# Token blocks on GpSimd's queue, keys transposed by DMA, the gate's sum on GpSimd

### Which function is being tuned?

```python
shift, scale, gate = jnp.split(jax.nn.silu(c) @ w_ada[l] + b_ada[l], 3, axis=-1)
shift_c, scale_c, gate_c = jnp.split(jax.nn.silu(c_ctx) @ w_ada[l] + b_ada[l], 3, axis=-1)
h = rmsnorm(x, norm_w[l]) * (1.0 + scale[:, None]) + shift[:, None]
hc = rmsnorm(xc, norm_w[l]) * (1.0 + scale_c) + shift_c
p = h @ w_in[l]                                   # 4096 x 1024 @ 1024 x 9216
pc = hc @ w_in[l, :, :HG_COLS]                    # 256 context tokens
...
oc, s_f, s_b = bidir_scan(qc, kcf, kcb, vc, gcf, gcb, s0, s0)   # S_t = diag(f_t) S_{t-1} + k_t v_t^T
o, _, _ = bidir_scan(q, kf, kb, v, gf, gb, s_f, s_b)
y_hg = hgrn_out(o, p[..., 4 * HG_WIDTH:HG_COLS], hg_onorm_w[l], x.dtype)
y_cv = conv_branch(p[..., HG_COLS:], conv_w[l], grid=True)
y = jnp.concatenate([y_hg, y_cv], axis=-1) @ w_out[l]
x = x + gate[:, None] * y
return rmsnorm(x, final_norm_w)
```

### Which lines change?

- Token block 0 of stage P stays on SyncE's queue, its four tiles now between the adaLN weights. All later blocks are loaded by GpSimd's queue, in fixed job slots (`load_at`). A block's squares and norm are moved one job further ahead of its transposes, and the transposes themselves one job later; the last block gets buffers that are free earlier.
- The keys of a job are transposed by a DMA on SyncE's queue from SBUF to SBUF, in place of four transposes on TensorE and a copy out of PSUM on VectorE. The PSUM bank that this frees goes to the values of stage P (two banks in turn), and stage C's ring of projection banks gets a fifth one.
- The adaLN gate, before 16 float matmuls in slots 1 to 3 of stage C with a broadcast operand, is now summed over the 8 weight pieces on GpSimd, one piece in each of slots 1 to 8; two float matmuls with ones in slot 10 sum over partitions.
- The second-direction weights `wzb` come in two halves, one of them in a buffer that stage P no longer needs; small constants of stage C have a semaphore of their own; `gate_bc`'s memory serves stage P first.

```diff
@@ -94,17 +94,23 @@
...
         junk = sb(stP, "junk", [128, D], BF16)
-        khat = [sb(stP, f"khat{i}", [128, 512], BF16) for i in range(3)]
+        khat = [sb(stP, f"khat{i}", [128, 512], BF16) for i in range(2)]
         kts = [sb(stP, f"kts{i}", [128, 4, 128], BF16) for i in range(2)]
-        vt2 = sb(stP, "vt2", [128, 4, 128], BF16)
+        gb16 = gate_bc[:].bitcast(BF16)
+        vt2 = gb16[:, 0:512].rearrange("p (a b) -> p a b", b=128)
+        khat.append(gb16[:, 512:1024])
+        kts.append(gb16[:, 1024:1536].rearrange("p (a b) -> p a b", b=128))
         carry = sb(stP, "carry", [128, NH])
...
         ones512 = W[:, 3076:3332].bitcast(BF16)
-        vt = [W[:, 3332 + 256 * i:3588 + 256 * i].bitcast(BF16).rearrange("p (a b) -> p a b", b=128) for i in range(2)] + [vt2[:]]
-        wzb = W[:, 4 * D:8 * D].bitcast(BF16).rearrange("p (h j c) -> p h j c", h=NH, j=KD)
+        vt = [W[:, 3332 + 256 * i:3588 + 256 * i].bitcast(BF16).rearrange("p (a b) -> p a b", b=128) for i in range(2)] + [vt2]
+        wzb_sb = [W[:, 6 * D:8 * D].bitcast(BF16), hTp[0][:].rearrange("p j t -> p (j t)")]
+        wzb = [w.rearrange("p (h j c) -> p h j c", h=4, j=KD) for w in wzb_sb]
...
@@ -116,20 +122,20 @@
...
         set_of = {0: [0, 1, 2, 3], 1: [4, 5, 6, 7], 2: [8, 9, 10, 11], 3: [0, 1, 2, 3], 4: [4, 5, 6, 7], 5: [8, 9, 10, 11],
-                  6: [0, 1, 2, 3], 7: [4, 5], 8: [6, 7, 0, 1]}
+                  6: [0, 1, 2, 3], 7: [4, 5], 8: [6, 7, 8, 9]}
         home = [set_of[p][i] for p in range(NPREP) for i in range(prep_tiles[p])]
...
-        nth_at = [home[:xi + 1].count(home[xi]) for xi in range(NT)]
+        nth_at = [1 if xi < 4 else home[4:xi + 1].count(home[xi]) for xi in range(NT)]
         last_at = [max([prep_of[y] for y in range(xi) if home[y] == home[xi]], default=-1) for xi in range(NT)]
-        xT_at = {p: 2 + 4 * (p - 1) if p < 8 else 28 for p in range(1, NPREP)}
-        sq_at = {}
-        for p in range(1, NPREP):
-            sq_at[p] = [xT_at[p] - 3 + i // 2 for i in range(prep_tiles[p])]
-        sq_at[7] = [xT_at[7] - 3] * 2
-        sq_at[8] = [25, 25, 27, 27]
+        xT_at = {p: 3 + 4 * (p - 1) if p < 8 else 29 for p in range(1, NPREP)}
+        xT_per = {p: 2 if p < 7 else 4 if p == 7 else 3 for p in range(1, NPREP)}
+        sq_at = {p: [xT_at[p] - 4 + i // 2 for i in range(prep_tiles[p])] for p in range(1, NPREP)}
+        sq_at[1] = [0, 0, 0, 0]
         rstd_at = {p: max(sq_at[p]) for p in sq_at}
+        load_at = {3: 1, 4: 6, 5: 10, 6: 14, 7: 18, 8: 22}
         ssq = sb(stP, "ssq", [128, NT]); rstd = sb(stP, "rstd", [128, NT])
...
@@ -156,8 +162,7 @@
...
             for p in range(1, NPREP):
-                per = 4 if preps[p][0] == "ctx" else 2
-                out += [(p, j) for j in range(KD) if xT_at[p] + j // per == n]
+                out += [(p, j) for j in range(KD) if xT_at[p] + j // xT_per[p] == n]
             return out
...
@@ -184,6 +189,17 @@
...
+        def load_xt(e, xi):
+            p = prep_of[xi]
+            kind, b = preps[p]
+            xd = {"pre": x_pre, "own": x_own, "ctx": x_ctx}[kind]
+            row = (4 * b + xi - tile0[p]) * 128
+            if last_at[xi] >= 0:
+                e.wait_ge(S["p_xT"], KD * (last_at[xi] + 1))
+            elif home[xi] >= NXT:
+                e.wait_ge(S["p_ada"], KD)
+            e.dma_start(out=homes[home[xi]], in_=xd[row:row + 128, :]).then_inc(S[f"d_y{xi}" if xi < 4 else f"d_x{home[xi]}"], 16)
         def stageP_sp(e):
...
@@ -196,54 +212,39 @@
...
-            def load_xt(xi):
-                p = prep_of[xi]
-                kind, b = preps[p]
-                xd = {"pre": x_pre, "own": x_own, "ctx": x_ctx}[kind]
-                row = (4 * b + xi - tile0[p]) * 128
-                if last_at[xi] >= 0:
-                    e.wait_ge(S["p_xT"], KD * (last_at[xi] + 1))
-                elif home[xi] >= NXT:
-                    e.wait_ge(S["p_ada"], KD)
-                e.dma_start(out=homes[home[xi]], in_=xd[row:row + 128, :]).then_inc(S[f"d_x{home[xi]}"], 16)
             load_ss(0)
...
             load_ss(2)
-            load_xt(0)
             load_ss(3)
+            load_xt(e, 0)
+            load_ss(4)
+            load_xt(e, 1)
+            load_ss(5)
             e.dma_start(out=lbl[:].rearrange("p a b c -> p (a b c)"), in_=lbl_d[:, :]).then_inc(S["d_lbl"], 16)
-            e.dma_start(out=onw[:], in_=onw_d[:, :]).then_inc(S["d_misc"], 16)
-            e.dma_start(out=convw[:].rearrange("p a b -> p (a b)"), in_=convw_d[:, :]).then_inc(S["d_misc"], 16)
             e.dma_start(out=normw[:], in_=normw_d[:, :]).then_inc(S["d_misc"], 16)
             e.dma_start(out=badafm[:], in_=badafm_d[:, :]).then_inc(S["d_misc"], 16)
-            load_xt(1)
-            load_xt(2)
-            load_xt(3)
-            for c in range(4, KD):
-                load_ss(c)
-            e.dma_start(out=gate_bc[:], in_=badag_d[:, :]).then_inc(S["d_gb"], 16)
-            for xi in range(4, NT):
-                load_xt(xi)
-        def job_keysT(e, n):
-            h, d, hT, N, k, own = jobs[n]
-            tb = pb[3][:, :].bitcast(BF16)
-            e.wait_ge(S["v_kh"], n + 1)
-            if n > 0:
-                e.wait_ge(S["v_kt"], n)
-            for i in range(N // 128):
-                tr = e.transpose(out=tb[:, i * 128:(i + 1) * 128], in_=khat[n % 3][:, i * 128:(i + 1) * 128], identity=ident_b[:])
-            tr.then_inc(S["p_kT"], 1)
+            load_xt(e, 2)
+            load_ss(6)
+            load_xt(e, 3)
+            load_ss(7)
+            e.dma_start(out=onw[:], in_=onw_d[:, :]).then_inc(S["d_misc2"], 16)
+            e.dma_start(out=convw[:].rearrange("p a b -> p (a b)"), in_=convw_d[:, :]).then_inc(S["d_misc2"], 16)
+            for n in range(NJ):
+                N = jobs[n][3]
+                e.wait_ge(S["v_kh"], n + 1)
+                if n >= 3:
+                    e.wait_ge(S["p_P"], n - 2)
+                e.dma_start(out=kts[n % 3][:, 0:N // 128, :], in_=khat[n % 3][:, 0:N], transpose=True).then_inc(S[f"d_kP{n % 3}"], 16)
...
             h, d, hT, N, k, own = jobs[n]
-            e.wait_ge(S["v_kt"], n + 1)
+            e.wait_ge(S[f"d_kP{n % 3}"], 16 * (n // 3 + 1))
             e.wait_ge(S["v_v"], vidx(n) + 1)
...
                 closes = i == N // 128 - 1 and k == NBP and h % 4 == 3
-                mm = e.matmul(bank[:, (h % 4) * 128:(h % 4 + 1) * 128], lhsT=kts[n % 2][:, i, :], rhs=vt[vidx(n) % 3][:, i, :],
+                mm = e.matmul(bank[:, (h % 4) * 128:(h % 4 + 1) * 128], lhsT=kts[n % 3][:, i, :], rhs=vt[vidx(n) % 3][:, i, :],
                               start=opens, stop=closes)
...
@@ -294,13 +295,14 @@
...
                     e.wait_ge(S["v_ev"], 4 * NPREP)
-                    e.wait_ge(S["d_zb"], 16)
+                if d == 1 and h % 4 == 0:
+                    e.wait_ge(S[f"d_zb{h // 4}"], 16)
                 if n >= 2:
...
                         e.wait_ge(S["a_ev" if j % 2 == 0 else "v_ev"], j // 2 + 1)
-                    mm = e.matmul(pb[n % 2][:, 0:N], lhsT=wpa[:, h, 0, j, :] if d == 0 else wzb[:, h, j, :], rhs=hT[:, j, 0:N],
+                    mm = e.matmul(pb[n % 2][:, 0:N], lhsT=wpa[:, h, 0, j, :] if d == 0 else wzb[h // 4][:, h % 4, j, :], rhs=hT[:, j, 0:N],
                                   start=(j == 0), stop=(j == KD - 1))
...
@@ -314,15 +316,13 @@
...
                 if own:
-                    if vidx(n) > 0:
-                        e.wait_ge(S["v_v"], vidx(n))
+                    if vidx(n) > 1:
+                        e.wait_ge(S["v_v"], vidx(n) - 1)
                     for i in range(N // 128):
                         for j in range(KD):
-                            mm = e.matmul(pb[2][:, i * 128:(i + 1) * 128], lhsT=hT[:, j, i * 128:(i + 1) * 128],
+                            mm = e.matmul(pb[2 + vidx(n) % 2][:, i * 128:(i + 1) * 128], lhsT=hT[:, j, i * 128:(i + 1) * 128],
                                           rhs=wpa[:, h, 1, j, :], start=(j == 0), stop=(j == KD - 1))
                     mm.then_inc(S["p_v"], 1)
-                if n >= 2:
-                    job_keysT(e, n - 2)
...
@@ -331,7 +331,7 @@
...
                 xi = tile0[p] + i
-                e.wait_ge(S[f"d_x{home[xi]}"], 16 * nth_at[xi])
+                e.wait_ge(S[f"d_y{xi}" if xi < 4 else f"d_x{home[xi]}"], 16 * nth_at[xi])
                 if xi > 0:
...
@@ -358,8 +358,6 @@
...
                 evict(0, j, first[j])
-            for i in range(2):
-                squares(1, i)
             e.wait_ge(S["v_lb"], 2)
...
@@ -392,19 +390,11 @@
...
-            def keys_copy(n):
-                N = jobs[n][3]
-                e.wait_ge(S["p_kT"], n + 1)
-                if n >= 2:
-                    e.wait_ge(S["p_P"], n - 1)
-                e.tensor_copy(out=kts[n % 2][:, 0:N // 128, :],
-                              in_=pb[3][:, :].bitcast(BF16)[:, 0:N].rearrange("p (a b) -> p a b", b=128)).then_inc(S["v_kt"], 1)
             def keys(n):
...
```

(105 more changed lines are left out.)

### What does the profiler show before the change?

The page is one execution under the profiler, slowest core; times in us unless marked ns, Lnnn a source line. Parts: engine busy times, 40 slices in busy tenths (PEclk is TensorE's granted clock), DMA queues, the critical chain, the costliest instruction groups (busy, mean ns, idle before and its releaser), DMA issues.

```text
span 1000.7 us, 22191 instructions; the slowest of 8 cores (995.4 to 1000.7 us)
## 1 busy us (share of the span) xinstructions
PE 932.1 (93%) x6880; PEld 541.1 (54%) x6880; DVE 671.6 (67%) x1188; ACT 555.9 (56%) x920; POOL 400.1 (40%) x549
## 2 busy tenths in 40 slices
PE   6779999979989999999999999999999999799996
PEld 1157777757745545555555555555555555344442
DVE  0046766656865668888888888888888888534533
ACT  1266766673455546666766666666666666312222
POOL 0223222320013236455464555546455464434342
PEclk9889999998999999999999999999999999899999
DMA  8997265390050015216025134043043035624442
GB/s 259 288 238 164 86 134 132 54 169 2 2 173 7 7 22 79 39 22 111 13 36 92 18 61 68 17 65 59 18 70 54 17 65 90 142 85 142 144 148 105
DMA packets 63122, 87.47 MB, mean 87 GB/s; under 512 B 37536, under 2 KB 37536, under 8 KB 62112
## 3 DMA queue, kind: packets, MB, share of 16 engines
q1 hardware_dynamic: 48208, 56.69, 19.6%
q0 software_dynamic: 14800, 29.36, 18.4%
HBM read 98.62 MB, written 8.39 MB: 107 GB/s over the span
## 4 chain that ended last, share of the span: by engine, by line
PE 84%; POOL 4%; ACT 3%; DMA 3%; issue 2%; DVE 2%; SPq 1%; ACTq 0%; DVEq 0%; POOLq 0%
PE pb L639 44%; PE pb L780 11%; PE pb L748 6%; PE pb L321 5%; PE pb L303 4%; PE pb L254 2%; POOL s_xt L479 2%; PE pb L264 2%; DMA s_W<-w_ss 2%; PE pb L668 1%; PE pb L632 1%; DMA s_wpa<-w_pa 1%; ACT s_junk L337 1%; PE pb L657 1%; POOL s_W L479 1%
## 5 line engine op out<-in xcount | busy, mean ns | idle before, releaser
L639 PE MATMUL pb<-s_hT_own,s_wc 128*128 128x512 bf16 x1024 | 238.8, 381 | 1.8 <-DVE s_gate_bc L988 1.8
L639 PE MATMUL pb<-s_hT_own,s_wh 128*128 128x512 bf16 x1024 | 235.8, 379 | 0.0
L639 PEld LDWEIGHTS pb<-s_hT_own,s_wc 128*128 128x128 bf16 x1024 | 98.0, 98 | 109.8 <-issue 6.4
L639 PEld LDWEIGHTS pb<-s_hT_own,s_wh 128*128 128x128 bf16 x1024 | 97.7, 98 | 106.7
L1183 POOL TENSOR_SCALAR s_acc<-s_u,s_convw 128x512 f32<-128x512 f32 x32 | 22.9, 716 | 183.3 <-PE pb L692 170.3
L780 PE MATMUL pb<-s_hT_own,s_ymixT 128*128 128x512 bf16 x384 | 89.5, 382 | 2.0 <-POOL s_ymixT L1140 0.9
L321 PE MATMUL pb<-s_wpa,s_hTp 128*128 128x128 bf16 x1024 | 69.6, 232 | 0.0
L303 PE MATMUL pb<-s_hTp,s_wpa 128*128 128x512 bf16 x256 | 62.3, 387 | 7.2 <-DMA s_wpa<-w_pa 7.1
L1115 POOL TENSOR_SCALAR s_SpF<-s_UF,s_rF 128x128 bf16<-128x128 f32 x120 | 44.7, 373 | 58.4 <-DVE s_UF L926 55.9
L321 PEld LDWEIGHTS pb<-s_wpa,s_hTp 128*128 128x128 bf16 x1024 | 67.1, 105 | 1.2 <-issue 0.6
L748 PEld LDWEIGHTS pb<-s_wh,s_hT_own 128*128 128x128 bf16 x1024 | 60.9, 99 | 11.4 <-issue 4.1
(11 more groups left out here) (159 smaller groups left out, 1871.3 us busy)
## 6 DMA issues: line engine op xcount, KB each, us to landing
s_wh<-w_hd POOLq DMA_DIRECT2D x8, 1280.0 KB, 12.2
s_wc<-w_cv POOLq DMA_DIRECT2D x8, 1024.0 KB, 10.2
s_W<-w_ss SPq DMA_DIRECT2D x7, 1024.0 KB, 16.6
s_xt<-x_pre SPq DMA_DIRECT2D x12, 512.0 KB, 17.3
s_xt<-x_own SPq DMA_DIRECT2D x12, 512.0 KB, 7.8
s_wc<-x_own SPq DMA_DIRECT2D x11, 512.0 KB, 3.7
out<-s_wc SPq DMA_DIRECT2D x11, 512.0 KB, 2.6
s_wpa<-w_pa POOLq DMA_DIRECT2D x8, 512.0 KB, 11.6
```

Of the source, the lines that this page charges most:

```text
L639: mm = e.matmul(bank[:, :], lhsT=w[:, j, :], rhs=hT_own[:, b, j, :], start=(j == 0), stop=(j == KD - 1))
```

### How fast was the old version?

| what | value |
|---|---|
| median of 3 runs | 1003.8 us (1002.1 to 1005.19) |
| profiled execution: time, span of its slowest core | 1001.74 us, 1000.7 us |
| busy share of the span: PE, VectorE, ScalarE, GpSimd | 93%, 67%, 56%, 40% |
| chain that ended last: PE, GpSimd, ScalarE, DMA | 84%, 4%, 3%, 3% |
| 100 to 150 us (stage P): PE, VectorE, ScalarE, GpSimd busy in 50 us | 45.36, 34.68, 34.54, 13.59 us |
| 500 to 800 us (stage C): the same in 300 us | 299.56, 249.37, 202.01, 156.49 us |
| DMA share of 0 to 20, 20 to 40, 40 to 60, 60 to 80, 80 to 100 us | 0.84, 1.01, 0.88, 0.99, 0.73 |
| job 7's first projection starts, on the chain | 98.61 us |
| job 31's first projection starts, on the chain | 241.79 us |
| the four key transposes of one job on the chain | 0.22 us |
| PE's wait at the head of stage C for VectorE (L748 <- L997) | 3.6 us |

### What happened to the run time?

Change in run time: +2.6%.

The changed kernel is slower: the ratio to the kernel before is 1.0265, with a 95% interval of 1.0243 to 1.0288. The median of all six runs is 1039.27 us against 1002.39 us; three of the six had the cores of one die at a lower clock and are left out of the ratio, and the other three took 1028.31 to 1030.23 us. The profiled execution took 1029.8 us, its slowest core 1028.8 us.

What follows compares the result with a forecast made beforehand. PE was taken to bound the kernel, with 84% of the chain that ended last. The terms -22 (token blocks), -8 (keys), -14 (gate), -2 (fifth bank) and +4 (start) sum to -42 us: 962 us, range 944 to 980.

Steps and rivals of the forecast that it cites:

- Keys: Stage P: four transposes a job leave PE, with some waits for their copies; 8 us saved over 48 jobs.
- Gate: Stage C: 14.2 us of float matmuls become two, about 1.8 us, and a 1.8 us wait goes; 14 us saved.
- Token blocks: Stage P, job 7 to job 31: one more job between a block's scale and transposes wins back 22 of 27 us.
- Start: Kernel start, DMA full for 80 us: transfers pause near 50 us, weights of heads 5 to 7 come later; 4 us added.
- The fifth PSUM bank: Start of stage C: it takes perhaps 2 us off PE's 3.6 us wait.
- The strongest way to the other side: GpSimd's queue starves the first eight jobs (15 us); transposes wait behind bulk loads (2 us in 24 jobs each): 1025 us.
- Slower: Whole kernel: the outcome that the change makes it slower, chance 0.05, against 0.92 for faster and 0.03 for within 0.3%.

### Why was the prediction wrong?

The forecast was 962 us, a gain of 42 us; measured was a loss of 2.65%, about 27 us. The main causes are two, and each was seen by undoing it alone. The keys' DMA transposes cost 2.0% (with them back on PE, the ratio to the kernel before is 1.0069 instead of 1.0265), because they stand beside weight and token loads in flight: without the four weight loads PE's waits for them fell from 30.5 to 12.8 us. The gate's sum on GpSimd costs 1.5% (with it back on PE, 1.0114), because its pieces stand in the loop that leads from one slot to the next: five slots took 23.2 us instead of 17.7. With both undone the rest of the change gains 0.9% (0.9908, 0.9884 to 0.9933).

- **Keys, predicted -8 us (four transposes a job leave PE): the step that failed is that a DMA transpose "lands in 2.4 us, within the three jobs that it has".** 2.4 us was the median, and also the shortest, of 64 transposes of stage C before the change; the longest took 14.4 us. In stage P the transposes share the engines with 9.4 MB of weights (HBM reads fell from 98.62 to 89.18 MB with these loads left out) and with the token blocks, and land in up to 16.3 us. PE waited 30.5 us for transposes, 24.2 us of it in the jobs of 512 tokens; the other 6.4 us fell in the short last jobs, of which the prediction had expected no gain.

  PE also lost clock: behind the two longest waits (8.4 and 8.9 us) the granted clock over 32 value matmuls was 0.63 (179.9 to 182.7 us) and 0.52 (209.5 to 212.8 us) of full speed (0.50 is its lower level, 1.2 GHz), and they took 2.82 and 3.38 us instead of 1.80 us at 1.00. With the four weight loads left out, and memsets in their place, the waits fell to 12.8 us and stage P ended 26 us earlier. The profile of before had a row that tells it; its DMA view from 375 to 385 us, where one transpose follows 1.8 us behind a weight load:

```profile
s_wh<-w_hd POOLq DMA_DIRECT2D x1, 1280.0 KB, 12.8
s_kt<-s_kh SPq DMA_TRANSPOSE x1, 11.2
```

  PE's own gain was right in size: undisturbed jobs follow every 4.61 us instead of 4.84, and the copies are gone. It was never collected where the loads run. The Trainium skill, page "DMA: Bandwidth & Descriptors", section "Queues, rings and completion order", says that each DMA engine takes turns between its queues, packet by packet; the trace agrees in so far as both queues move packets in one window, but how the turns make 15.4 us out of 2.5 was not settled. Cutting the loads into pieces of a fifth or a quarter left 27.0 us of waits; of the two cures tried, fewer bytes beside the transposes helped and smaller issues did not.

- **Gate, predicted -14 us (16 float matmuls become two): the step that failed is "GpSimd, half busy there, has room" for the pieces.** The matmuls did go (two of them remain, 1.7 us on the chain), but stage C and the output took 740.6 us instead of 722.9 us, and 723.9 us with the gate alone put back on PE: the pieces cost 12 + 16.7 = 29 us, some 27 us of it in five slots of 23.2 us instead of 17.7. GpSimd's idle time lies in one place of the slot, the 6 to 8 us before PE's sum of squares; behind it, GpSimd is on the loop, and the pieces were put there. A busy share of a half says nothing of where the idle half is. Moved into the idle place, the pieces still lengthened the slots to 20 us (723.1 us to the end, no better than before the change), because there they slow VectorE (a scan takes 1.54 or 2.78 us beside them instead of 0.67 us, and PE waits 9.3 us for what follows the scans), which was not foreseen either.

- **Token blocks, predicted -22 us between job 7 and job 31 (a block's scale gets one more job's time): right in kind, too large.** PE's wait for scaled blocks went from 17.3 us to 0.4 us. With keys and gate undone, jobs 7 to 27 took 98.4 us instead of 113.8 us, 15.4 us gained; but jobs 27 to 31 took 33.5 us instead of 29.4 us, since the last blocks now meet ScalarE's evictions and squares there, for which PE waits 7.2 + 1.4 us. Net 11 us, half of the term.

- **Start, predicted +4 us: right.** Job 6's projection starts 3.6 us later than before (93.06 against 89.48 us).

- **The fifth PSUM bank, predicted -2 us: the wait went, the time did not.** PE's wait for VectorE at stage C's head fell from 3.6 to 1.4 us, but PE then waits 4.8 us there for a DMA transpose of stage C's keys beside the gate's own weights (1.3 us at most before). The change adds 512 KB to these, since `gate_bc` is now loaded there and no longer at the start. With keys and gate both put back, stage C and the output took 727.1 us, 4.2 us more than before the change.

- **The strongest way to the other side that the prediction saw named the right mechanism**, transposes that wait beside bulk loads, and its 1025 us comes near the measured 1029 us, but that is luck: it put 2 us in every job and 15 us at the start, while the waits came as three of 5 to 9 us beside the loads, the start lost 3.6 us, and the gate added the rest. "Slower" was given 5%. For the gate no way to lose was considered at all.

Not tried: the keys by DMA with the weights loaded at another time and with their real values, and gate pieces cut small enough for VectorE.

### What carries over to other kernels?

A latency is read from its worst row in the company that it will keep, not from its median: look up what one small transfer took while a bulk load of the same size was in flight. Before work goes to a "half busy" engine, draw one period of its timeline and see which side of its one long wait the work will stand on, and what VectorE does at that moment. And undo the parts of a bundled change one by one: here two parts that cost 3.6% hid one that gains 0.9%.

### What did the runs show of the hardware that was not expected?

- With the gate's pieces moved ahead in the slot, three VectorE instructions that began during one of GpSimd's instructions on 128x1024 floats ended only after it. A scan of 128x260 floats, 0.67 us by itself, took 1.54 us beside a tensor_scalar and ended 0.54 us after it; beside a tensor_tensor it took 2.78 us and ended 0.56 us after it. A copy of 128x4 floats took 2.07 us instead of 0.17 us and ended 0.03 us after the tensor_tensor. In the changed kernel the same tensor_tensor ran beside VectorE's products with a PSUM operand (L931), which kept their 0.35 us each. The Trainium skill, page "GPSIMD Engine Reference", section "Specifications", says that GpSimd's SBUF interfaces are shared with VectorE, with contention for VectorE's instructions of two SBUF inputs or in a two-port mode. The rows of the scan, which has two SBUF inputs, and of the products, which have one, agree; in which mode the copy ran no row shows.
- A DMA transpose of 128x512 in bfloat16 landed in 2.4 to 2.5 us with no bulk load in flight and in 15.4 us, three times almost to the tenth (15.44, 15.38, 15.38 us), beside weight and token loads that filled the engines.
